# A hybrid decoder layer on eight cores: three more raw places for the middle weights, and the last up block's parts ahead of the next weights' parts

### What is the reference?

```python
h = rms_norm(x, norm_pre_mix)
xa, u, q, k, v, gates = split(h @ w_in)
ya = rglru_branch(xa, ...)                       # causal conv, gates, scan
yb = s5_branch(u, ..., glu_w, glu_b)             # complex scan, GELU, GLU
yc = dilated_window_attention(q, k, v, ...)
g = sigmoid(gates)                               # three gates of 1024 columns
merged = g[0] * (ya @ w_proj_a) + g[1] * (yb @ w_proj_b) + g[2] * (yc @ w_proj_c)
x = x + rms_norm(merged @ w_out, norm_post_mix)
h2 = rms_norm(x, norm_pre_mlp)
x = x + rms_norm(square(relu(h2 @ mlp_w1)) @ mlp_w2, norm_post_mlp)
```

### What was edited?

Two things are changed. First, three more raw places (`raw_m`) for the middle products are laid over rows of the recurrent branch that its last scan has left (its second input row and what follows), so that the middle rotates over thirteen places; their first three tiles are asked for within the attention, after the third to fifth of its six steps. Second, at the first down block ScalarE and VectorE make the parts of the last up block's squared row before, not after, the parts of the next four weights.

```diff
-RAW, RAW_S, RAW_H, RAW_E = 4, 1, 5, 5
+RAW, RAW_S, RAW_H, RAW_E, RAW_M = 4, 1, 5, 5, 3
+RAW_M_AT = RAW + RAW_S + RAW_H + RAW_E
...
-MIDDLE_RAW = [*range(RAW), *range(RAW + RAW_S + RAW_H, RAW + RAW_S + RAW_H + RAW_E), RAW]
+MIDDLE_RAW = [*range(RAW), *range(RAW + RAW_S + RAW_H, RAW + RAW_S + RAW_H + RAW_E), RAW, *range(RAW_M_AT, RAW_M_AT + RAW_M)]
...
+        LX1_AT = 4 * (NL + CW - 1 + 7) // 32 * 32
...
+        raw_m = [at("S", f"raw_m{n}", [P, KD * P], off=LX1_AT + n * 4 * KD * P) for n in range(RAW_M)]
+        assert LX1_AT + RAW_M * 4 * KD * P <= LA0_AT and LX1_AT >= 4 * K_B * M
...
             x = raw_slot(i)
+            if x >= RAW_M_AT:
+                return raw_m[x - RAW_M_AT][:]
...
+        w_in += x_in[0:RAW_M]
...
-            eng.wait_ge(w_in[raw_slot(i)], 16 * sum(raw_slot(x) == raw_slot(i) for x in range(i + 1)))
+            eng.wait_ge(w_in[raw_slot(i)], (16 if raw_slot(i) >= RAW_M_AT else 0) + 16 * sum(raw_slot(x) == raw_slot(i) for x in range(i + 1)))
...
                         for x in range(n - 2, RAW_E if n == HP - 1 else n - 1):
                             weight(I_GLU + RAW + x)
+                    if n == 2:
+                        sy.wait_ge(lru_h, T_XA)
+                        sy.wait_ge(lru_mm, 2 * T_XA)
+                    if 2 <= n < 2 + RAW_M:
+                        weight(I_GLU + RAW + RAW_E + 1 + n - 2)
...
-                        weight(i)
+                        if not 0 < i - (I_GLU + RAW + RAW_E) <= RAW_M:
+                            weight(i)
...
                 elif name == "own":
+                    if OWN[n][0:2] == ("down", 0):
+                        own_high(n - 1)
                     weights_to(ahead(n))
-                    if n and OWN[n - 1][0] in ("up", "down") or OWN[n - 1][0] == OWN[n][0] == "c":
+                    if n and OWN[n][0:2] != ("down", 0) and OWN[n - 1][0] in ("up", "down") or OWN[n - 1][0] == OWN[n][0] == "c":
                         own_high(n - 1)
...
-                    if OWN[n][0] == "down":
-                        weights_to(ahead(n))
                     due = OWN[n - 1][0] == "up" or OWN[n - 1][0] == OWN[n][0] == "c"
                     first = OWN[n][1] == 0
                     if due and first:
                         own_low(n - 1)
+                    if OWN[n][0] == "down":
+                        weights_to(ahead(n))
```

### Where does the old version spend its time?

One profiled execution on the slowest core, in us unless ns is written; L12 is line 12 of the kernel. 1 busy time (PEld: TensorE's weight loads), 2 busy tenths in 40 slices (PEclk: granted clock), 3 DMA queues, 4 the chain that ended last, 5 costly groups with the idle time before them and its releaser, 6 DMA issues.

```text
span 674.9 us, 12194 instructions; the slowest of 8 cores (666.4 to 674.9 us)
## 1 busy us (share of the span) xinstructions
PE 605.7 (90%) x4846; PEld 553.1 (82%) x4846; DVE 488.8 (72%) x1021; ACT 296.1 (44%) x504; POOL 43.5 (6%) x65
## 2 busy tenths in 40 slices
PE   3799999989899999999982699999998799997995
PEld 3699999888889898888962558589998799987995
DVE  2989999799998646777857836255433599997873
ACT  5730100221112215766678336255404767776660
POOL 0000000000000040322130112110000000000000
PEclk9999999999999999999987699999999878887887
DMA  8707358144554467777775336365995979889910
GB/s 246 251 19 145 58 59 209 42 78 85 104 102 95 110 154 126 201 199 203 198 220 160 107 112 192 122 193 192 257 311 157 323 231 329 281 280 296 297 65 33
DMA packets 47352, 115.45 MB, mean 171 GB/s; under 512 B 10896, under 2 KB 20432, under 8 KB 47296
## 3 DMA queue, kind: packets, MB, share of 16 engines
q1 hardware_dynamic: 42672, 98.02, 52.3%
q0 software_dynamic: 4624, 16.65, 9.2%
HBM read 99.72 MB, written 12.84 MB: 167 GB/s over the span
## 4 chain that ended last, share of the span: by engine, by line
PE 52%; DVE 27%; issue 8%; ACT 7%; DMA 4%; SPq 1%; DVEq 0%; POOL 0%; ACTq 0%; POOLq 0%
PE ps L1637 20%; PE ps L1812 8%; PE ps L1788 6%; PE ps L1817 4%; DVE xc L1021 3%; DVE xc L1393 2%; DMA x_raw<-in_x 2%; PE ps L1873 2%; DVE sums L1439 2%; PE ps L1917 2%; DVE ext_lo L1113 1%; PE ps L1896 1%; DMA raw_h<-in_w 1%; DVE hid_hl L1420 1%; DVE w_lo L1113 1%
## 5 line engine op out<-in xcount | busy, mean ns | idle before, releaser
L1637 PE MATMUL ps<-xg_hi,w_hi 128*128 128x344 f32 x528 | 117.6, 331 | 20.1 <-DVE w_lo L1113 14.4
L1637 PE MATMUL ps<-xg_lo,w_hi 128*128 128x344 f32 x528 | 113.0, 323 | 0.0
L1637 PE MATMUL ps<-xg_hi,w_lo 128*128 128x344 f32 x528 | 112.8, 322 | 0.0
L1637 PEld LDWEIGHTS ps<-xg_hi,w_hi 128*128 128x128 f32 x528 | 87.7, 191 | 30.3 <-DVE w_lo L1113 15.6
L1637 PEld LDWEIGHTS ps<-xg_lo,w_hi 128*128 128x128 f32 x528 | 89.8, 191 | 0.0
L1637 PEld LDWEIGHTS ps<-xg_hi,w_lo 128*128 128x128 f32 x528 | 89.7, 191 | 0.0
L768 ACT ACTIVATE w_hi<-w_raw 128x1024 fp32r<-128x1024 f32 x45 | 47.3, 1053 | 95.6 <-PE ps L1637 94.8
L1439 DVE TENSOR_REDUCE sums<-ps 128x132 f32<-128x264 f32 x64 | 27.3, 428 | 32.9 <-PE ps L1817 32.6
L1812 PE MATMUL ps<-h_hl,w_hi 128*128 128x264 f32 x200 | 33.6, 316 | 12.2 <-DVE w L1113 12.2
L1812 PEld LDWEIGHTS ps<-h_hl,w_hi 128*128 128x128 f32 x200 | 28.6, 211 | 13.5 <-issue 13.3
L1113 DVE TENSOR_TENSOR w<-w_raw,w_hi 128x1024 bf16<-128x1024 f32 x23 | 28.2, 1231 | 12.2 <-ACT w_hi L768 12.0
(11 more groups left out here) (339 smaller groups left out, 1192.5 us busy)
## 6 DMA issues: line engine op xcount, KB each, us to landing
w_raw<-in_w SPq DMA_DIRECT2D x86, 512.0 KB, 5.9
raw_h<-in_w SPq DMA_DIRECT2D x35, 512.0 KB, 6.2
out_keep<-stage SPq DMA_DIRECT2D x17, 514.0 KB, 7.0
x_raw<-in_x SPq DMA_DIRECT2D x8, 514.0 KB, 10.2
raw_s<-in_w SPq DMA_DIRECT2D x7, 512.0 KB, 6.5
lx<-out_keep POOLq DMA_DIRECT2D x6, 512.0 KB, 4.4
kv<-out_keep POOLq DMA_DIRECT2D x6, 512.0 KB, 6.3
stage<-out_keep POOLq DMA_DIRECT2D x6, 512.0 KB, 6.3
```

The source lines that it names most:

```text
L1637: mm = pe.matmul(set_piece(b, q), w[:, b, k], x[:, k, piece], start=(k == 0 and part == 0), stop=(k == KD - 1 and part == 2))
```

### What were the times without the change?

| | |
|---|---|
| median of 3 runs | 676.79 us (676.19 to 709.41) |
| profiled execution, own time | 676.92 us |
| its span, slowest core (core 0) | 674.9 us |
| spans of the 8 cores | 666.4 to 674.9 us |
| granted TensorE clock, core 0 | 0.931 |
| busy: TensorE, VectorE, ScalarE | 90%, 72%, 44% of the span |
| DMA issue to landing, median, w_raw / raw_h / raw_s | 5.9 / 6.2 / 6.5 us |
| DMA engines, slices 25 to 28 of 40 (405 to 472 us) | 6, 3, 6, 5 tenths busy |
| moved by DMA | 115.45 MB, 171 GB/s on average |

### Did it help?

New time over old: 0.988, so faster.

The kernel after takes 668.7 us (median of 4 runs) against 676.49 us before (median of 4 runs): a ratio of 0.988, 95% interval 0.9844 to 0.9917, or about 8 us less. One execution of each kernel ran in a slower state of the chip (709.41 and 681.62 us) and is left out of the ratio, not of the medians. The profiled execution took 667.55 us (676.92 us before).

What follows compares the result with a forecast made beforehand. The prediction took TensorE's waits for operands to lie on the path that sets the end. Output product 3.7 us plus first down block 3.5 us gave 7.2 us off 676.8: 669.6 us, between 665.5 and 674.5.

Steps and rivals of the forecast that it cites:

- The first out weights come before branch c ends: Output product: ordinary raw places free earlier, so the first four output weights should be there before branch c ends; no separate size.
- The later out weights, from the sixth block on, are asked for no sooner but land sooner: Output product: first later weight lands near 523.6, against a split at 526.95; about 3.4 us, 3.7 us with both gaps closed.
- The first down block's stall of 3.9 us gives way to a gap of 1.3 us, net 3.5 us: First down block: low part asked first removes 3.92 us stall, leaves about 1.3 us gap; slow matmuls shrink; net 3.5 us.
- The early loads in the attention cost little: Attention: the three early loads fall where DMA engines are little over half busy; no cost was put in the sum.
- What could have undone the gain: Second down block and gate weights: wait shifts, early loads delay gate weights a few microseconds; near 678 us, no separate chance.
- the gain is only TensorE's clock: Down stretch, rival from the follow-ups: higher granted clock is the gain; new order alone gives 668 to 669 us; no chance given.

### Why was the prediction right, and which term was too small?

The prediction was 669.6 us, the time is 668.7 us, and both causes that it named were there. The main cause of the gain is two separate waits of TensorE that were shortened: the output product gets its weights sooner (3.5 us), and in the first down block the stall for the last up block's low part is gone (4.4 us, with a wait of 1.3 us left in its place). Alone, the new order of the parts gave 671.44 us and the three places 672.73 us against 676.08 us before; the two gains of 4.64 and 3.35 us add up to 8.0 us, and the whole change gains 7.8 us by the medians. Each single gain is uncertain by some microseconds (3.0 to 10.8 us for the order alone, by its interval), so the split rests on the stretches of the profiled executions. From the first out block to the first up block it is 20.7 and 20.9 us with the early out weights and 24.2 to 24.9 us where they are asked for as late as before; from the first up block to the end 123.2 to 123.3 us with the new order and 127.7 to 128.1 us without.

- *The first out weights come before branch c ends.* Right. They are asked for 13.3 us ahead of the first out block (before 3.85 us), and TensorE no longer waits for the second block's weight. With the three places kept and only these loads held back to where they were, the gain of the out stretch was gone: 24.3 us (before 24.2, after 20.7), 671.61 us in all.
- *The later out weights, from the sixth block on, are asked for no sooner but land sooner; with the two gaps of TensorE ahead of them (2.16 and 2.12 us) closed as well, worth 3.7 us.* Right in the cause, a little high, and in its size partly luck. From their request to ScalarE's first split it took 5.07 us in the mean of eight cores, 8.85 us before: 3.8 us sooner. The prediction was worked out on core 0, where this took longest before (9.56 us), and with 6.2 us to landing, the median on the profile page of before, which was too long: in core 0 before, five loads had been asked for in the 5 us ahead of these, after only one. The two errors partly cancel; in core 0 itself the stretch shrank by 5.2 us. The Trainium skill, page "DMA: Bandwidth & Descriptors", section "Issuing engines are not separate DMA queues", says that DMAs started by different engines end up on the same 16 DMA engines and interleave there; 8.85 against 5.07 us is in line with it, though here all these loads are started by SyncE. The stretch shrank by 3.5 us in the mean. The closing of the two gaps added nothing: from that first split to the first up block it is 14.5 us in every core before, with the gaps, and no less after without them. In cores 1 and 6 after it is 15.5 and 15.2 us: in core 1 TensorE waits 2.51 us (1.16 us before) until ScalarE has read the first two blocks' sums, since ScalarE first waits for the sixth block's weight, and the eight matmuls behind that wait take 2.12 us.
- *The first down block's stall of 3.9 us gives way to a gap of 1.3 us, net 3.5 us.* The gap was 1.30 us in every core. The term as a whole was too small: from the first up block to the end the time fell by 4.4 us (127.7 to 123.2 us), and with this order alone the last stretch was 123.3 us. The mis-sized part is the slow matmuls behind the stall. In core 4 the wait shrank by 2.75 us (4.05 to 1.30), but TensorE came to the second weight tile of the second down block 4.15 us sooner, counted from the start of the first block's last tile (before 8.91 us, after 4.76 us); the whole last stretch of core 4 shrank by 4.11 us. The other 1.4 us are the granted clock, 0.69 after the stall and 1.00 after the gap: eight matmuls took 2.11 us and then 1.20 us. In cores 2 to 5 the last stretch shrank by 1.3 to 2.1 us more than the wait. The prediction saw one slow matmul of 0.59 us and left 0.9 us for all of them (3.5 less the 2.6 between stall and gap).
- *The early loads in the attention cost little.* They cost nothing that can be seen: 109.3 us from ScalarE's last copy of q to the first glu product, before and after.
- *What could have undone the gain: a wait that only moves to the second down block, and early loads that delay the gate weights.* The first half happened, at the 1.30 us that the sum had counted; the second did not.

A rival was that the gain is only TensorE's clock, since in the profiled execution of before four cores ran the down blocks at about 0.8. It falls: in 21 of 25 other executions of the kernel before no core's mean clock was below 0.956, and their median was 675.9 us. The places alone left the stall in, all cores without that low clock, and the time was 672.73 us; and removing the stall alone gave 671.44 us, not the whole gain.

What is only part of an answer is how much room is needed. With no new place and the last four branch-c tiles in other places than the ones that the out weights use, the kernel took 673.8 us and the out stretch 22.9 us, so 1.3 of the 3.5 us come from that alone in the profiled execution, and by the medians 2.3 us where the three places bring 3.35 us. That three is the number needed was not tried.

### What carries over to other kernels?

At a change of stage, look at which buffers the last products of the old stage hold: the first weights of the new stage can be asked for only when those are free, and everything behind them in the queue is late as well, here 3.8 us for weights whose own request had not moved. Where one small operand ends a long sum, make it ahead of work that is needed later, and price the stall with the slowed matmuls behind it: here, in one core, 2.75 us of wait were worth 4.15 us.

### What did the runs show that was not expected?

A lower granted clock need not cost time. In the profiled execution of before, the windows of cores 0 and 4 over most of the up blocks (columns as above) are

```profile
541.00:604.00 63.00, 62.54 (x529) 58.90 (x530) 62.28 (x132) 46.95 (x97) 0.00 (x0) 0.80 0.85 277
```

```profile
541.00:604.00 63.00, 58.13 (x541) 53.34 (x540) 62.35 (x131) 47.25 (x98) 0.00 (x0) 0.97 0.85 277
```

with clocks of 0.80 and 0.97, yet VectorE is busy 62.3 us of 63 in both, and from the first up block to the end of the stall in the first down block it is 73.11 us in core 0 and 73.10 us in core 4. VectorE sets the pace there, and TensorE's busy time only fills up (62.54 against 58.13 us). In the down blocks, where TensorE sets the pace (in core 0 it is busy for all 48 us from 616 to 664), the low clock did cost time: from the end of that stall to the end of the span it is 60.3 us in core 0 (clock 0.77) against 54.3 us in core 4 (0.94).
